# History numerators from split row sums and split value weights, own values one step sooner, and 42 convolution taps moved ahead

## The chip, the cores and the metric

The program runs on the 8 cores of one Trainium2 chip, the same program on every core, each with its own 128 prompt frames and one of the 8 sampled streams. No core waits for another. The metric is the device time of the slowest core, in microseconds (us).

## The reference, cut to what matters

One layer of a streaming encoder: three branches (a matrix memory called mLSTM, a convolution module, an attention over 256 memory tokens), merged by gates, then a feed-forward block. Everything is float32. What the change touches is the numerator of the matrix memory and the depthwise convolution:

```
xn = RMSNorm(x)                        # 1024 channels
q, k, v = xn @ w_in[...]               # 4 heads x 256
num = w_inter * (q @ C_before) + (q k^T * decay) @ v     # C_before: all earlier frames
u = ga * sigmoid(gb)                   # gated linear unit, 1024 channels
c[t] = sum over w = 0..30 of conv_w[w] * u[t - 30 + w] + conv_b
```

A core doesn't carry the memory C through the earlier frames. It takes the 896 frames that aren't its own (the history), forms scores between its own queries and those frames, weighs them by decay (P), and needs P times the values v of the history. As v = xn_hist @ W_v, the product is taken as (P @ xn_hist) @ W_v: first the row sums U = P @ xn_hist (for 4 heads 1024 channels x 128 frames each), then the history numerator of head h as U_h times the value weights of that head (1024 x 256).

## The kernel before, in words

All operands lie with channels on the 128 partitions, as 8 tiles (KT = 8). Weights are streamed in units of 128 x 1024 floats (512 KB) through a ring of 11 places, `w_raw`; SyncE issues the load of unit u once unit u - 11 has been used up (`w_used`, L415). `w_low` is the same memory as `w_raw` under another name: a unit can be overwritten in place by the low part of itself. TensorE runs through the units in a fixed order, written out by hand, and the other engines have their own written order; only semaphores tie them.

Two kinds of product occur. A plain float32 product appears in the trace as two MATMUL rows (and two weight loads) for one call. A product in the rounded form, fp32r, is one row; to keep the precision an operand X is split as X_hi = round(X) and X_lo = X - X_hi, and X times Y is taken as three products: hi times hi, lo times hi, hi times lo. The scores of the history (`hist_scores`, L635) and the row sums (`hist_rows`, L649) are already formed in this way, with 512 columns each. In the trace the names of an fp32r tile tell the two apart, and the shape column calls both f32.

The stages around the change, in the order of TensorE:

- the gated stage: 16 units of the gated linear unit, GLU0 to GLU0+15, 176 columns a call (L508). ScalarE takes each result out (L961, L965) and VectorE multiplies a pair (`glue`, L1390) into `ext`, the input of the convolution.
- own queries and keys, then turned queries, then `hist_scores` for 7 tiles of history with VectorE splitting tiles and rows beside it.
- `hist_rows(k)` for k = 0..7: 21 calls each, into PSUM bank 2 + k % 2. ScalarE copies each result to `U_X` (L1046), and from k = 2 on TensorE waits until the copy of k - 2 has been made (`u_read`).
- for each head h: `head_values(h)`, the values of the core's own frames, 16 calls of 144 columns in banks 0 and 1 (L683), which VectorE copies to `v_T` (L1551); then `hist_values(h)`, 8 float32 calls of 256 columns with `U_X` as the weights of the array and the value weights moving (L695), and one small product (L698). Behind head 1's own values stand the small products of `decays` (L718). ScalarE takes each numerator out (`keep_inter`, L1050).
- the units of the cross-attention queries and the output gate, with the rest of the attention work between them.

The convolution is done on VectorE: 8 channel tiles x 31 taps = 248 instructions (NTAP), each `c_out = ext * tap + c_out` over 174 columns (L1477; the first tap of a tile is L1474). `conv(first, last)` issues taps by number, and its calls are spread by hand over the stages: 36 behind the gated stage, some beside the queries, keys and scores, 85 beside `hist_rows` and 42 beside the heads. A layer norm over the channels follows (`ln_total`, L1524). VectorE and ScalarE work strictly in their written order.

Of the kernel before, what the change touches and what calls it, by code (L numbers as in the profile page):

```python
# [164 lines left out]
def trunk(nc, a, o):  # L165
    ctx = ExitStack()
    with ctx:
# [57 lines left out]
        U_X = sb("U_X", [P, KT, H, P], F32, s_R)  # L225
# [23 lines left out]
        sb("A_room", [P, KT, HIST + H * P])  # L249
        q_lo = sb("q_lo", [P, KT, H, P], F32R)  # L250
# [41 lines left out]
        s_U.close()  # L292
        s_at = ExitStack()
# [12 lines left out]
        s_num.close()  # L306
        s_t = ExitStack()
# [25 lines left out]
        w_gained = sem("w_gained")  # L333
        n_sq, n_red, n_col, n_var, n_pow, n_diag, n_bc, n_scl, s_done, halved = (
# [37 lines left out]
        def wait_loaded(eng, u):  # L372

            eng.wait_ge(w_loaded[raw_slot(u)], 16 * (u // RAW + 1))

# [28 lines left out]
        def _(sp):  # L404
# [42 lines left out]
            for u in range(RAW, NU):  # L447
# [3 lines left out]
                load_w(u)  # L451
                if u == GLU0 + 14:

                    sp.wait_ge(own_dve, KT)
                    sp.dma_start(o["mem_k"], mk_T[:, :, 0:MEM_OWN]).then_inc(mem_stored, 16)
                    sp.wait_ge(own_act, KT)
                    sp.dma_start(o["mem_v"], mv[0:MEM_OWN, 0]).then_inc(mem_stored, 16)
                    sp.dma_start(ext[:, :, NH + OWNP:S_IN], a["state_conv"]).then_inc(ext_loaded, 16)
# [37 lines left out]
        def _(pe):  # L496
# [142 lines left out]
            def hist_rows(k):  # L639

                if k >= 2:
                    pe.wait_ge(u_read, k - 1)
# [26 lines left out]
            def head_tile(h, k):  # L669

                return raw(V0 + 2 * h + k // 4).rearrange("p k c -> p (k c)").rearrange("p (k c) -> p k c", k=4)[:, k % 4]
# [15 lines left out]
            def hist_values(h):  # L687

                if h == 0:
                    pe.wait_ge(u_read, KT)  # L690
                    pe.wait_ge(p_sum, HT)
                if h > 1:
                    pe.wait_ge(inter_read, h - 1)
                for k in range(KT):
                    last = nc.tensor.matmul(PS[:, 2 + h % 2, 0:DH], U_X[:, k, h], head_tile(h, k), start=k == 0, stop=k == KT - 1)  # L695
# [46 lines left out]
            for k in range(KT):  # L742
                hist_rows(k)
            for h in range(H):
                head_values(h)
# [177 lines left out]
        def _(act):  # L923
# [116 lines left out]

            for k in range(KT):
# [4 lines left out]
                nc.scalar.activation(U_X[:, k].rearrange("p h c -> p (h c)"), PS[:, 2 + k % 2, :], ACT.Copy, scale=cols[:, V_MIX, k:k + 1]).then_inc(u_read, 1)  # L1046
# [32 lines left out]

            keep_inter(0)  # L1080
            keep_inter(1)
            decay_exp()
# [171 lines left out]
        def _(dve):  # L1254
# [138 lines left out]

            def chunk_steps(u):
# [24 lines left out]
            for u in range(Q0):  # L1419
# [5 lines left out]
                elif u >= GLU0 and (u - GLU0) % 2:  # L1425
                    glue((u - GLU0) // 2)

# [40 lines left out]
            def conv(first, last):  # L1468

                for i in range(first, min(last, NTAP)):  # L1470
                    w, k = i % (2 * CW) // 2, i // (2 * CW) * 2 + i % 2
                    src = ext[:, k, NH - CB + w:NH - CB + w + C_LEN]
                    if w == 0:
                        steps.mark(nc.vector.tensor_scalar(c_out[:, k], src, taps[:, k, 0:1], cols[:, V_CB, k:k + 1], ALU.mult, ALU.add))  # L1474
                    else:
                        steps.wait(1)
                        steps.mark(nc.vector.scalar_tensor_tensor(out=c_out[:, k], in0=src, scalar=taps[:, k, w:w + 1],  # L1477
                                                                  in1=c_out[:, k], op0=ALU.mult, op1=ALU.add))


            dve.wait_ge(ext_loaded, 16)
            dve.wait_ge(glu_done, KT)
            chain = {1: gate_read, 4: log_sigmoid, 5: mask, 6: sum_forget, 7: less_b, 8: all_gates, 9: all_maximum, 10: maxima, 11: ends, 12: exponents}
            conv_at = {2: 36, 3: 40, 13: 44, 14: 48, 15: 52}
            conv(0, 36)
# [11 lines left out]
            for k in range(KT):  # L1497
# [3 lines left out]
                conv(56 + 2 * k, 58 + 2 * k)  # L1501

            gate_columns()
            for t in range(HT):
# [10 lines left out]
                conv(72 + 7 * t, 79 + 7 * t)  # L1515
            row_subtract(HT - 2)
            row_subtract(HT - 1)
            conv(121, 206)
# [29 lines left out]
            for h in range(H):  # L1548
# [3 lines left out]
                conv(206 + 12 * h, 218 + 12 * h)  # L1552
# [355 lines left out]
```

## Time and profile before

| | us |
|---|---|
| median of 3 runs | 626.23 (625.67 to 626.25) |
| the profiled execution's own time | 625.73 |
| its span, first to last instruction, slowest core | 623.9 |
| spans of the 8 cores | 621.4 to 623.9 |

The profile shows the slowest core of one execution. PE is TensorE's matmuls, PEld its weight loads, DVE VectorE, ACT ScalarE, SPq the queue of SyncE, which issues the DMAs. The execution's own time is 1.8 us longer than the span: starting and ending lie outside it. Durations below come from this one execution, which is 0.5 us under the median of the three.

| engine | busy us | share |
|---|---|---|
| PE | 603.5 | 97% |
| DVE | 266.3 | 43% |
| ACT | 127.8 | 20% |

The row of a matmul lasts longer than the time until the next one may start, since matmuls are pipelined; what a matmul costs in a dense stretch is the distance between starts.

### The profile page before, as it was taken

The page shows a single profiled execution, that of the slowest core. Times are in us where ns is not written, and L with a number is a line of the kernel's source. Part 1 is how long each engine was busy: PE and PEld are TensorE (multiplying, and loading weights), DVE is VectorE, ACT ScalarE, POOL GpSimd, SP SyncE. Part 2 cuts the span into 40 slices and gives each one's busy share as a digit, 9 for nine tenths or more (in the row PEclk, how much of TensorE's full clock was granted, in tenths as well). Part 3 has the DMA queues.
Part 4 walks back from the last instruction along what each step waited for, and adds up shares of the span by engine and source line. Part 5 has one row for each costly group of instructions (what it writes and reads, how often), then busy time and mean ns, then how long its engine had stood idle before and what let it go on. Part 6 is the DMA issues. An engine that isn't in the chain of part 4 may idle for free.

```text
span 623.9 us, 10601 instructions; the slowest of 8 cores (621.4 to 623.9 us)
## 1 busy us (share of the span) xinstructions
PE 603.5 (97%) x4392; PEld 569.6 (91%) x4392; DVE 266.3 (43%) x733; ACT 127.8 (20%) x296; POOL 18.7 (3%) x44
## 2 busy tenths in 40 slices
PE   3999999999989999999999999999999999999995
PEld 2889999999978887899987889999999999999995
DVE  3242221759848889825564321111113722222003
ACT  4103311231423331110247320000012200001000
POOL 3000000000000000000000000000001000000000
PEclk9999999999999999999999999999999999999998
DMA  8996787347376000064694466688988778878821
GB/s 237 307 312 195 264 246 215 98 143 266 135 145 175 2 0 1 1 239 152 199 343 148 130 209 206 214 267 271 304 265 276 238 264 279 273 269 268 269 101 38
DMA packets 39184, 124.19 MB, mean 199 GB/s; under 512 B 9272, under 2 KB 9912, under 8 KB 38624
## 3 DMA queue, kind: packets, MB, share of 16 engines
q1 hardware_dynamic: 39136, 123.51, 62.8%
q8 instruction: 35, 0.57, 0.4%
q14 instruction: 13, 0.11, 0.1%
HBM read 121.21 MB, written 2.28 MB: 198 GB/s over the span
## 4 chain that ended last, share of the span: by engine, by line
PE 94%; DVE 3%; DMA 1%; ACT 1%; issue 1%; SPq 0%; DVEq 0%
PE PS L508 47%; PE PS L913 7%; PE PS L635 6%; PE PS L649 6%; PE PS L522 5%; PE PS L531 5%; PE PS L683 3%; PE PS L587 2%; PE PS L618 2%; PE PS L695 2%; PE PS L666 2%; DMA w_raw<-in_weights 1%; PE PS L820 1%; PE PS L844 1%; PE PS L808 1%
## 5 line engine op out<-in xcount | busy, mean ns | idle before, releaser
L508 PE MATMUL PS<-A_own,w_raw 128*128 128x144 f32 (+1 forms) x1152 | 155.6, 293 | 0.0
L508 PEld LDWEIGHTS PS<-A_own,w_raw 128*128 128x128 f32 x1152 | 150.4, 190 | 1.6 <-issue 1.5
L508 PE MATMUL PS<-f_op,w_raw 128*128 128x144 f32 x704 | 87.0, 286 | 0.0
L508 PEld LDWEIGHTS PS<-f_op,w_raw 128*128 128x128 f32 x704 | 86.5, 190 | 0.4 <-issue 0.2
L1477 DVE SCALAR_TENSOR_TENSOR c_out<-ext,taps,c_out 128x174 f32<-128x174 f32 x240 | 76.7, 393 | 0.0
L913 PE MATMUL PS<-G_op,w_raw 128*128 128x144 f32 x352 | 43.3, 286 | 0.0
L913 PEld LDWEIGHTS PS<-G_op,w_raw 128*128 128x128 f32 x352 | 43.2, 190 | 0.0
L1676 DVE SCALAR_TENSOR_TENSOR ga<-g_th,PS 128x144 f32<-128x144 f32 x24 | 7.3, 304 | 81.1 <-PE PS L508 81.1
L522 PE MATMUL PS<-A_mem,w_raw 128*128 128x256 f32 x128 | 31.5, 406 | 10.5 <-DMA w_raw<-in_weights 10.5
L522 PEld LDWEIGHTS PS<-A_mem,w_raw 128*128 128x128 f32 x128 | 25.7, 205 | 14.3 <-issue 10.5
L531 PE MATMUL PS<-w_raw,A_mem 128*128 128x128 f32 x256 | 29.7, 277 | 0.0
L531 PEld LDWEIGHTS PS<-w_raw,A_mem 128*128 128x128 f32 x256 | 29.0, 192 | 0.1
L1695 DVE TENSOR_SCALAR y_o<-PS,cols 128x144 f32<-128x144 f32 x16 | 5.9, 368 | 50.8 <-ACT l_sq L1163 50.8
L1146 ACT ACTIVATE g_th<-PS 128x144 f32<-128x144 f32 x24 | 7.0, 290 | 92.1 <-PE PS L508 92.1
L635 PE MATMUL PS<-q_hi,x_hi 128*128 128x512 f32 x56 | 22.7, 406 | 1.6 <-DVE q_lo L1499 1.6
L649 PE MATMUL PS<-P_hi,R_hi 128*128 128x512 f32 x56 | 22.4, 400 | 0.2 <-DVE w_low L1466 0.2
L649 PE MATMUL PS<-P_lo,R_hi 128*128 128x512 f32 x56 | 22.2, 396 | 0.0
L635 PE MATMUL PS<-q_hi,x_lo 128*128 128x512 f32 x56 | 22.1, 395 | 0.0
L635 PE MATMUL PS<-q_lo,x_hi 128*128 128x512 f32 x56 | 22.1, 394 | 0.0
L649 PE MATMUL PS<-P_hi,w_low 128*128 128x512 f32 x56 | 22.0, 394 | 0.0
L1191 ACT ACTIVATE f_th<-ga 128x144 f32<-128x144 f32 x22 | 7.1, 323 | 70.4 <-DVE ga L1760 70.4
L1760 DVE TENSOR_TENSOR ga<-PS,rms 128x144 f32<-128x144 f32 x22 | 6.8, 307 | 33.8 <-PE PS L508 33.8
(265 smaller groups left out, 764.2 us busy)
## 6 DMA issues: line engine op xcount, KB each, us to landing
w_raw<-in_weights SPq DMA_DIRECT2D x202, 512.0 KB, 4.7
w_raw<-in_x_rows SPq DMA_DIRECT2D x8, 512.0 KB, 7.9
A_hist<-in_x_chunks SPq DMA_DIRECT2D x7, 512.0 KB, 5.3
x_in<-in_x_chunks SPq DMA_DIRECT2D x3, 512.0 KB, 6.8
C_S<-in_state_c SPq DMA_DIRECT2D x1, 1028.0 KB, 9.5
out_state_s<-C_S SPq DMA_DIRECT2D x1, 1028.0 KB, 7.0
cache_kT<-in_cache_k SPq DMA_DIRECT2D x1, 1024.0 KB, 12.7
cache_v<-in_cache_v SPq DMA_DIRECT2D x1, 1024.0 KB, 11.9
```

What stands on the lines that cost most here:

```text
L508: last = nc.tensor.matmul(out_tile(out_no(u), width), raw(u)[:, k], moving(k), start=k == 0, stop=k == KT - 1)
L522: last = nc.tensor.matmul(PS[:, bank(u), 0:MEM], raw(u)[:, k], A_mem[:, k], start=k == 0, stop=k == KT - 1)
L531: last = nc.tensor.matmul(PS[:, bank(u), P * z:P * (z + 1)], A_mem[:, k, P * z:P * (z + 1)], raw(u)[:, k], start=k == 0, stop=k == KT - 1)
L587: last = nc.tensor.matmul(PS[0:n, slice_bank(t), cols_], x, (w_state_g if t < HT else w_state_in)[:, k, cols_], start=k == 0, stop=k == KT ...
L618: last = nc.tensor.matmul(PS[:, 4 + k % 4, P * h:P * (h + 1)], raw(WK0 + 2 * h + z)[:, k], q_T[:, 2 * h + z, 0:P], start=z == 0, stop=z == 1)
L635: last = nc.tensor.matmul(PS[:, t % 2, :], x[:, t % 2, k], q[:, k].rearrange("p h c -> p (h c)"), start=k == 0 and i == 0, stop=k == KT - ...
L649: last = nc.tensor.matmul(PS[:, 2 + k % 2, :], x, p[:, t].rearrange("p h c -> p (h c)"), start=t == 0 and i == 0, stop=t == HT - 1 and i == 2)
L666: last = nc.tensor.matmul(y_tile(k), raw(RO0 + r)[:, k], v_all[:, r - 1 if r else HT], start=r == 0 and k % 3 == 0, stop=r == HT and k in ...
L683: last = nc.tensor.matmul(out_tile(n, NOWN), head_tile(h, k)[:, P * c:P * (c + 1)], A_own[:, k, NH:NCOL], start=k == 0, stop=k == KT - 1)
L695: last = nc.tensor.matmul(PS[:, 2 + h % 2, 0:DH], U_X[:, k, h], head_tile(h, k), start=k == 0, stop=k == KT - 1)
L913: last = nc.tensor.matmul(out_tile(n, NOWN), raw(u)[:, j], G_op[:, k], start=k == 0, stop=k == FT - 1)
L1477: steps.mark(nc.vector.scalar_tensor_tensor(out=c_out[:, k], in0=src, scalar=taps[:, k, w:w + 1], in1=c_out[:, k], op0=ALU.mult, op1=ALU.add))
```

## The change

Four parts. First, the history numerators: ScalarE writes the row sums rounded, `U_hi`, where it wrote `U_X`, and VectorE forms `U_lo` from PSUM and `U_hi`; ScalarE makes a rounded copy of each value unit (`value_split`, into `vw_hi_a` for head 0 and two turning places `vw_hi_b` for the others), and VectorE overwrites the unit in place with its low part (`value_low`). `hist_values` takes three fp32r products per channel tile, 24 calls of 256 columns in place of 8 float32 calls of 256. The second wait of `hist_rows` is now for `U_lo` (`u_low`).

Second, because a value unit is overwritten before its history product, the own values of head h + 1 are formed ahead of the history product of head h.

Third, the taps: 42 of the 248 are issued in the gated stage, 7 behind each `glue` from the third pair on, and every later `conv` call has its numbers shifted; 72 instead of 85 stand in the `hist_rows` stage, 9 behind each `U_lo`, and 13 instead of 42 beside the heads.

Fourth, the load of the convolution state (`ext`) is issued three units sooner, and ScalarE's `decay_exp` stands behind the first numerator instead of the second.

The diff, cut to its core:

```diff
...
@@ -372,6 +382,14 @@
             eng.wait_ge(w_loaded[raw_slot(u)], 16 * (u // RAW + 1))
+        def by_head(unit):
+            return unit.rearrange("p k c -> p (k c)").rearrange("p (k c) -> p k c", k=KT // 2)
+        def value_high(h):
+            return vw_hi_b[:, (h - 1) % 2] if h else vw_hi_a
@@ -449,13 +467,14 @@
                 load_w(u)
+                if u == GLU0 + 11:
+                    sp.dma_start(ext[:, :, NH + OWNP:S_IN], a["state_conv"]).then_inc(ext_loaded, 16)
                 if u == GLU0 + 14:
...
                     sp.dma_start(o["mem_v"], mv[0:MEM_OWN, 0]).then_inc(mem_stored, 16)
-                    sp.dma_start(ext[:, :, NH + OWNP:S_IN], a["state_conv"]).then_inc(ext_loaded, 16)
                 if u == GLU0 + 6:
@@ -639,7 +658,7 @@
                 if k >= 2:
-                    pe.wait_ge(u_read, k - 1)
+                    pe.wait_ge(u_low, k - 1)
                 for t in range(HT):
@@ -668,7 +687,7 @@
-                return raw(V0 + 2 * h + k // 4).rearrange("p k c -> p (k c)").rearrange("p (k c) -> p k c", k=4)[:, k % 4]
+                return by_head(raw(V0 + 2 * h + k // 4))[:, k % 4]
@@ -689,10 +708,15 @@
                     pe.wait_ge(p_sum, HT)
+                    pe.wait_ge(u_low, KT)
                 if h > 1:
...
                 for k in range(KT):
-                    last = nc.tensor.matmul(PS[:, 2 + h % 2, 0:DH], U_X[:, k, h], head_tile(h, k), start=k == 0, stop=k == KT - 1)
+                    if k % 4 == 0:
+                        pe.wait_ge(vw_low, 2 * h + k // 4 + 1)
+                    w_hi, w_lo = value_high(h)[:, k], by_head(w_low[:, raw_slot(V0 + 2 * h + k // 4)])[:, k % 4]
+                    for i, (u, w) in enumerate(((U_hi, w_hi), (U_lo, w_hi), (U_hi, w_lo))):
+                        last = nc.tensor.matmul(PS[:, 2 + h % 2, 0:DH], u[:, k, h], w, start=k == 0 and i == 0, stop=k == KT - 1 and i == 2)
                     if k % 4 == 3:
@@ -741,8 +765,10 @@
                 hist_rows(k)
+            head_values(0)
             for h in range(H):
-                head_values(h)
+                if h + 1 < H:
+                    head_values(h + 1)
                 if h == 1:
@@ -1038,12 +1064,26 @@
+            def value_split(h):
+                if h == 0:
+                    act.wait_ge(sx_done, HT)
+                if h == 1:
+                    act.wait_ge(w_used, V0)
+                if h == 3:
+                    act.wait_ge(inter_done, 2)
+                for b in range(2):
+                    wait_loaded(act, V0 + 2 * h + b)
+                    nc.scalar.copy(value_high(h)[:, 4 * b:4 * b + 4], by_head(raw(V0 + 2 * h + b))).then_inc(vw_high, 1)
             for k in range(KT):
...
                     act.wait_ge(w_used, V0)
-                nc.scalar.activation(U_X[:, k].rearrange("p h c -> p (h c)"), PS[:, 2 + k % 2, :], ACT.Copy, scale=cols[:, V_MIX, k:k + 1]).then_inc(u_read, 1)
+                nc.scalar.activation(U_hi[:, k].rearrange("p h c -> p (h c)"), PS[:, 2 + k % 2, :], ACT.Copy, scale=cols[:, V_MIX, k:k + 1]).then_inc(u_read, 1)
+                if k == 3:
+                    value_split(0)
@@ -1077,9 +1117,12 @@
+            value_split(1)
+            value_split(2)
             keep_inter(0)
+            decay_exp()
             keep_inter(1)
-            decay_exp()
+            value_split(3)
             keep_inter(2)
@@ -1391,6 +1434,18 @@
+            def conv(first, last):
+                for i in range(first, min(last, NTAP)):
+                    w, k = i % (2 * CW) // 2, i // (2 * CW) * 2 + i % 2
+                    src = ext[:, k, NH - CB + w:NH - CB + w + C_LEN]
+                    if w == 0:
+                        steps.mark(nc.vector.tensor_scalar(c_out[:, k], src, taps[:, k, 0:1], cols[:, V_CB, k:k + 1], ALU.mult, ALU.add))
+                    else:
+                        steps.wait(1)
+                        steps.mark(nc.vector.scalar_tensor_tensor(out=c_out[:, k], in0=src, scalar=taps[:, k, w:w + 1],
+                                                                  in1=c_out[:, k], op0=ALU.mult, op1=ALU.add))
             def chunk_steps(u):
@@ -1424,6 +1479,12 @@
                     glue((u - GLU0) // 2)
+                    if u > GLU0 + 3:
+                        if u == GLU0 + 5:
+                            dve.wait_ge(ext_loaded, 16)
+                            dve.wait_ge(const_loaded, 16 * 6)
+                            dve.wait_ge(glu_done, 2)
+                        conv(7 * (u - GLU0 - 5) // 2, 7 * (u - GLU0 - 3) // 2)
@@ -1465,24 +1526,11 @@
-            def conv(first, last):
...
-            dve.wait_ge(ext_loaded, 16)
             dve.wait_ge(glu_done, KT)
             chain = {1: gate_read, 4: log_sigmoid, 5: mask, 6: sum_forget, 7: less_b, 8: all_gates, 9: all_maximum, 10: maxima, 11: ends, 12: exponents}
-            conv_at = {2: 36, 3: 40, 13: 44, 14: 48, 15: 52}
-            conv(0, 36)
+            conv_at = {2: 78, 3: 82, 13: 86, 14: 90, 15: 94}
+            conv(42, 78)
             for c in range(2 * KT):
@@ -1498,7 +1546,7 @@
                                                in1=q_hi[:, k].rearrange("p h c -> p (h c)").bitcast(F32), op0=ALU.mult, op1=ALU.subtract).then_inc(q_low, 1)
-                conv(56 + 2 * k, 58 + 2 * k)
+                conv(98 + 2 * k, 100 + 2 * k)
@@ -1512,10 +1560,21 @@
                     row_subtract(t - 2)
-                conv(72 + 7 * t, 79 + 7 * t)
+                conv(114 + 7 * t, 121 + 7 * t)
             row_subtract(HT - 2)
             row_subtract(HT - 1)
-            conv(121, 206)
+            for k in range(KT):
+                dve.wait_ge(u_read, k + 1)
+                nc.vector.scalar_tensor_tensor(out=U_lo[:, k].rearrange("p h c -> p (h c)"), in0=PS[:, 2 + k % 2, :], scalar=cols[:, V_MIX, k:k + 1],
+                                               in1=U_hi[:, k].rearrange("p h c -> p (h c)").bitcast(F32), op0=ALU.mult, op1=ALU.subtract).then_inc(u_low, 1)
+                conv(163 + 9 * k, 172 + 9 * k)
+            def value_low(h):
+                for b in range(2):
+                    dve.wait_ge(vw_high, 2 * h + b + 1)
+                    nc.vector.tensor_tensor(by_head(w_low[:, raw_slot(V0 + 2 * h + b)]), by_head(raw(V0 + 2 * h + b)),
+                                            value_high(h)[:, 4 * b:4 * b + 4].bitcast(F32), ALU.subtract).then_inc(vw_low, 1)
@@ -1549,7 +1608,8 @@
                     nc.vector.tensor_copy(v_T[:, 2 * h + c], out_tile(out_no(V0 + 2 * h, c), NOWN)).then_inc(own_dve, 1)
-                conv(206 + 12 * h, 218 + 12 * h)
+                value_low(h)
+                conv(235 + 4 * h, 239 + 4 * h)
                 if h == 2:
...
             steps.wait()
```

How the order changes on TensorE at the heads. Before, from the last row-sum product to the second head's history product (L649 `hist_rows`, L683 own values, L695 history numerators in float32, L718 decays):

```order
L649 MATMUL PS<-P_hi,w_low 128x512
L683 MATMUL PS<-A_own,w_raw 128x144 x16
L695 MATMUL PS<-w_raw,U_X 128x256 x8
L698 MATMUL PS<-ones,P_sum 128x1
L683 MATMUL PS<-A_own,w_raw 128x144 x16
L718 MATMUL PS<-m_rows,sel 128x128 x4
L718 MATMUL PS<-m_rows,sel 16x16 x4
L695 MATMUL PS<-w_raw,U_X 128x256 x8
```

The same place now (L668 row sums, L702 own values, L719 history numerators, of which the first three of 24 are shown for head 0 and for head 1):

```order
L668 MATMUL PS<-P_hi,w_low 128x512
L702 MATMUL PS<-A_own,w_raw 128x144 x32
L719 MATMUL PS<-vw_hi_a,U_hi 128x256
L719 MATMUL PS<-vw_hi_a,U_lo 128x256
L719 MATMUL PS<-w_low,U_hi 128x256
...
L722 MATMUL PS<-ones,P_sum 128x1
L702 MATMUL PS<-A_own,w_raw 128x144 x16
L742 MATMUL PS<-m_rows,sel 128x128 x4
L742 MATMUL PS<-m_rows,sel 16x16 x4
L719 MATMUL PS<-vw_hi_b,U_hi 128x256
```

The own values of heads 0 and 1 now follow each other with nothing between them, and each later head's own values stand one history product sooner.

VectorE from the end of the scores to the first layer-norm sum. Before (L1466 low parts of the rows, L1474 and L1477 taps, L1551 own values out of PSUM, L1534 decays):

```order
L1466 TENSOR_TENSOR w_low<-w_raw,R_hi 128x1024 x2
L1477 SCALAR_TENSOR_TENSOR c_out<-ext,taps,c_out 128x174 x3
L1474 TENSOR_SCALAR c_out<-ext,taps,cols 128x174 x2
L1477 SCALAR_TENSOR_TENSOR c_out<-ext,taps,c_out 128x174 x60
L1474 TENSOR_SCALAR c_out<-ext,taps,cols 128x174 x2
L1477 SCALAR_TENSOR_TENSOR c_out<-ext,taps,c_out 128x174 x18
L1551 COPY v_T<-PS 128x144 x2
L1477 SCALAR_TENSOR_TENSOR c_out<-ext,taps,c_out 128x174 x12
L1551 COPY v_T<-PS 128x144 x2
```

Now, the last two of the eight steps of the row sums and what follows them (L1568 `U_lo`, L1446 taps, L1610 own values, L1576 low parts of the value weights):

```order
L1568 SCALAR_TENSOR_TENSOR U_lo<-PS,cols,U_hi 128x512
L1446 SCALAR_TENSOR_TENSOR c_out<-ext,taps,c_out 128x174 x9
L1568 SCALAR_TENSOR_TENSOR U_lo<-PS,cols,U_hi 128x512
L1446 SCALAR_TENSOR_TENSOR c_out<-ext,taps,c_out 128x174 x9
L1610 COPY v_T<-PS 128x144 x2
L1576 TENSOR_TENSOR w_low<-w_raw,vw_hi_a 128x1024 x2
L1446 SCALAR_TENSOR_TENSOR c_out<-ext,taps,c_out 128x174 x4
L1610 COPY v_T<-PS 128x144 x2
L1576 TENSOR_TENSOR w_low<-w_raw,vw_hi_b 128x1024 x2
```

Where one run of taps that waits for nothing stood before head 0's copies, there is now a run of 9 behind the last `U_lo`, which itself waits for the last row sum.

ScalarE at the heads, now (L1084 row sums, L1077 rounded value weights, L1090 numerators, L1117 decays; before, it had the numerators and the decays alone):

```order
L1084 ACTIVATE U_hi<-PS,cols 128x512 x4
L1077 CAST vw_hi_a<-w_raw 128x1024 x2
L1084 ACTIVATE U_hi<-PS,cols 128x512 x4
L1077 CAST vw_hi_b<-w_raw 128x1024 x4
L1090 ACTIVATE num<-PS,gate_cols 128x257
L1117 ACTIVATE decay<-decay,gate_cols 128x128 x4
L1117 ACTIVATE decay_s<-decay_s,gate_cols 16x16 x4
L1090 ACTIVATE num<-PS,gate_cols 128x257
L1077 CAST vw_hi_b<-w_raw 128x1024 x2
```

The rounded weights of heads 1 and 2 are made ahead of the first numerator, those of head 3 behind the second, whose place they take over.

## Rows read from the trace of the kernel before

**Rows 1.** Part 1 of the page: each engine's busy time, share and instructions.

```profile
PE 603.5 (97%) x4392; PEld 569.6 (91%) x4392; DVE 266.3 (43%) x733; ACT 127.8 (20%) x296; POOL 18.7 (3%) x44
```

**Rows 2.** Waits of TensorE, whole span: who for whom, us, times, longest.

```profile
PE PS L522 <- DMA w_raw<-in_weights: 10.5, 1, 10.5
PE PS L635 <- DVE q_lo L1499: 1.6, 1, 1.6
PE PS L788 <- DVE v L1574: 0.4, 1, 0.4
```

**Rows 3.** The chain that ended last, through the heads: start, us, what.

```profile
235.88 35.26 PE PS L649 x150
271.14 3.92 PE PS L683 x32
275.06 3.45 PE PS L695 x16
278.51 0.12 PE PS L698 x2
278.63 4.03 PE PS L683 x32
282.66 1.37 PE PS L718 x16
284.03 3.65 PE PS L695 x16
...
302.99 2.07 PE PS L508 x16
```

**Rows 4.** Timeline of TensorE in the row sums: start, us, instruction.

```profile
263.28 0.40 PE L649 MATMUL PS<-P_hi,R_hi 128*128 128x512 f32 x1
...
265.61 0.40 PE L649 MATMUL PS<-P_lo,R_hi 128*128 128x512 f32 x1
```

**Rows 5.** Groups by shape, weight loads: weights' shape; busy us, mean ns of one.

```profile
L695 PEld LDWEIGHTS PS<-w_raw,U_X 128*128 128x128 f32 x64 | 11.9, 190 | 1.5
L649 PEld LDWEIGHTS PS<-P_lo,R_hi 128*128 128x128 f32 x56 | 10.6, 188 | 2.3
L797 PEld LDWEIGHTS PS<-C_S,q_T 128*16 128x16 f32 x16 | 1.4, 96 | 2.3 <-issue 0.9
```

**Rows 6.** Granted clock by stretch: PE, PEld, DVE, ACT, POOL busy, PEclk, DMA share, GB/s.

```profile
236.60:266.20 29.60, 29.60 (x129) 23.87 (x128) 25.52 (x83) 4.13 (x6) 0.00 (x0) 1.00 0.00 1
```

**Rows 7.** Timeline of VectorE and ScalarE around the heads.

```profile
256.44 5.68 DVE L1477 SCALAR_TENSOR_TENSOR c_out<-ext,taps,c_out 128x174 f32<-128x174 f32 x18
271.18 0.69 ACT L1046 ACTIVATE U_X<-PS,cols 128x512 f32<-128x512 f32 x1 [4.21 <-PE PS L649]
273.14 0.31 DVE L1551 COPY v_T<-PS 128x144 f32<-128x144 f32 x1 [11.02 <-PE PS L683]
```

**Rows 8.** Groups by shape, VectorE and ScalarE: busy us, mean ns of one, idle before.

```profile
L1499 DVE SCALAR_TENSOR_TENSOR q_lo<-PS,cols,q_hi 128x512 fp32r<-128x512 f32 x8 | 6.0, 750 | 2.8 <-ACT q_hi L1025 2.8
L1466 DVE TENSOR_TENSOR w_low<-w_raw,R_hi 128x1024 fp32r<-128x1024 f32 x7 | 8.4, 1218 | 0.0
L1034 ACT CAST R_hi<-w_raw 128x1024 fp32r<-128x1024 f32 x7 | 7.3, 1046 | 0.0
```

**Rows 9.** Timeline of VectorE in and behind the gated stage.

```profile
97.89 0.41 DVE L1390 SCALAR_TENSOR_TENSOR ext<-gb,ga 128x160 f32<-128x160 f32 x2 [4.36 <-ACT gb L965]
102.99 1.28 DVE L1411 TENSOR_TENSOR w_state_g<-w_state_in,cols 128x1088 f32<-128x1088 f32 x1
107.50 0.41 DVE L1390 SCALAR_TENSOR_TENSOR ext<-gb,ga 128x160 f32<-128x160 f32 x2 [2.85 <-ACT gb L965]
112.20 0.41 DVE L1390 SCALAR_TENSOR_TENSOR ext<-gb,ga 128x160 f32<-128x160 f32 x2 [4.29 <-ACT gb L965]
129.33 0.31 DVE L1488 COPY q_T<-PS 128x144 f32<-128x144 f32 x1 [5.40 <-PE PS L508]
```

**Rows 10.** ScalarE at the decays of head 2, and the load of `ext` with its landing.

```profile
296.65 1.28 ACT L1077 ACTIVATE decay<-decay,gate_cols 128x128 f32<-128x128 f32 x4 [8.34 <-DVE decay_s L1534]
297.83 0.89 ACT L1077 ACTIVATE decay_s<-decay_s,gate_cols 16x16 f32<-16x16 f32 x4
...
DMA to landing us min/median/max: 5.3/5.3/5.3
```

More of the change, by code:

```diff
@@ L224, in trunk @@
         R_hi = sb("R_hi", [P, HT, KT, P], F32R, s_R)
-        U_X = sb("U_X", [P, KT, H, P], F32, s_R)
+        U_hi = sb("U_hi", [P, KT, H, P], F32R, s_R)
         s_R.close()
@@ L249, in trunk @@
         sb("A_room", [P, KT, HIST + H * P])
+        s_ul = ExitStack()
+        U_lo = sb("U_lo", [P, KT, H, P], F32R, s_ul)
+        s_ul.close()
         q_lo = sb("q_lo", [P, KT, H, P], F32R)
@@ L292, in trunk @@
         s_U.close()
+        s_vh = ExitStack()
+        vw_hi_b = sb("vw_hi_b", [P, 2, KT, DH], F32R, s_vh)
+        s_vh.close()
         s_at = ExitStack()
@@ L306, in trunk @@
         s_num.close()
+        s_va = ExitStack()
+        vw_hi_a = sb("vw_hi_a", [P, KT, DH], F32R, s_va)
+        s_va.close()
         s_t = ExitStack()
@@ L333, in trunk @@
         w_gained = sem("w_gained")
+        u_low, vw_high, vw_low = sem("u_low"), sem("vw_high"), sem("vw_low")
         n_sq, n_red, n_col, n_var, n_pow, n_diag, n_bc, n_scl, s_done, halved = (
@@ L1466, in row_subtract @@
                 nc.vector.tensor_tensor(w_low[:, raw_slot(RO0 + 1 + t)], raw(RO0 + 1 + t), R_hi[:, t].bitcast(F32), ALU.subtract).then_inc(row_low, 1)
-            def conv(first, last):
[L1470 to L1478, printed above, removed]
-            dve.wait_ge(ext_loaded, 16)
             dve.wait_ge(glu_done, KT)
             chain = {1: gate_read, 4: log_sigmoid, 5: mask, 6: sum_forget, 7: less_b, 8: all_gates, 9: all_maximum, 10: maxima, 11: ends, 12: exponents}
-            conv_at = {2: 36, 3: 40, 13: 44, 14: 48, 15: 52}
-            conv(0, 36)
+            conv_at = {2: 78, 3: 82, 13: 86, 14: 90, 15: 94}
+            conv(42, 78)
             for c in range(2 * KT):
```

## The prediction

> **What bounds the kernel now.** I read the page's part 1 first: TensorE is busy for 97% of the span, VectorE for 43% and ScalarE for 20% [rows 1], so an instruction of VectorE or ScalarE costs time only where TensorE has to wait for it. Next the waits of TensorE: apart from the first weights (10.5 us) there is 1.6 us for the low parts of the queries and pieces of 0.4 us and less [rows 2]; none lies at the heads. Then the chain of waits at the heads: it runs without a gap through TensorE's own rows, from the row sums to the first query unit of the cross-attention at 302.99 [rows 3]. The change is thus worth what it takes off TensorE's rows there, less what TensorE comes to wait for. In these rows the history numerators are four stretches of 3.45 us (one of them 3.65, behind the small decays), 8 calls each, or 0.431 us a call. The reader should also see the clock: granted 1.00 in the row sums, the higher level of 2.4 GHz, while fp32r products run one behind the other [rows 6].
>
> **Part one, the history numerators on TensorE.** Each head loses 8 float32 calls (3.45 us) and gets 24 fp32r calls of 256 columns. No row shows fp32r at 256 columns; all 336 such calls have 512. These start 0.233 us apart: 263.28 to 265.61 is ten calls [rows 4]. Bounds: from below 0.1165 us, if the whole distance shrinks with the columns; from above 0.233, if something that doesn't depend on columns sets it. Between the ends: 512 columns at 2.4 GHz, one a cycle, are 0.213 us, so 0.0195 us of the 0.233 is left over. If that rest belongs to each call, a call of 256 costs 0.1067 + 0.0195 = 0.126 us. The float32 rows speak for a fixed rest and not a share: 3.92 us for 32 rows of 144 columns is 0.1225 and 3.45 for 16 rows of 256 is 0.2156 [rows 3], over 0.120 and 0.2133 by cycles a rest of 2.5 and 2.3 ns, the same at both lengths. I take 0.126: 24 x 0.126 = 3.02 us, 0.43 saved a head, 1.7 us in all. At the ends: 2.80 us a head (2.6 saved in all) and 5.59 (8.6 lost).
>
> The weight load is what could set a floor, since three are now made where a float32 call made two. Its row lasts 190 ns for 128 columns of weights in float32, 188 in fp32r, and 96 for 16 columns [rows 5]: the same work in both forms, and 94 ns for 112 columns, so some 107 ns of it grow with columns. That is below 0.126.
>
> The Trainium skill, page "TensorE: Matmul & The Clock Gate", section "What overlaps and what doesn't", speaks against this: a weight load lies beside a running matmul only where the two use different row groups, and here every load takes all rows. By that rule a call would be load plus matmul, an estimate of 0.107 + 0.107 = 0.213 us, 5.1 us a head, and the part would lose 6.6 us. The trace disagrees at 512 columns, where the sum would be 0.320 us and 0.233 is measured [rows 4].
>
> **Part two, the order at the heads, and the stall I expect.** Own values of head 1 now start right behind those of head 0, in the same banks 0 and 1, and so wait for VectorE's copy of head 0's first half. Before, VectorE stood idle for 11.02 us ahead of that copy [rows 7]. Now it is busy: the last row sum ends at 271.14, ScalarE writes U_hi from 271.18 to 271.87 [rows 7], U_lo follows (0.75 us like q_lo [rows 8], about 0.70 until the next may start) to 272.6, then 9 taps. Taps follow each other at 0.3125 us (18 in 5.68 us, the last one's 0.39 included [rows 7]), so 2.9 us, to 275.45; the copy takes 0.31, to 275.75. Head 0's own values end at 275.06 [rows 3]. TensorE waits 0.7 us. This is the one new wait I forecast; of the run of 9 taps, two or three more or fewer would move it by 0.3 us each.
>
> The rest of VectorE's chain keeps ahead. With the times of this forecast: value_low(0) is two of 1.22 us [rows 8], 276.0 to 278.4, wanted at 279.8 when head 1's own values end. Head 1's copies and low parts run from about 279.8 to 282.8, wanted at 288.3 behind own values of head 2 and the decays. Head 3 is the tightest: the decay sums end near 291.7 (before, at 296.6), ScalarE's exponentials take 2.1 us [rows 10], the second numerator 0.5, and only then come the two casts of head 3, 1.05 each [rows 8], to 296.4. The first low part is there at 296.9, the second at 298.1; the product of head 3 wants the first at 298.5 and the second half 1.5 us after. A margin of 1.6 us, and if that cover is gone TensorE waits for the difference.
>
> **Part three, beside the row sums.** A row sum takes 21 x 0.233 = 4.9 us. VectorE's step is now U_lo 0.70 and 9 taps 2.9, with 0.75 for ScalarE ahead of it: 4.35 us, under 4.9. TensorE's wait is for the step before last, so it stays free by over 3 us. ScalarE's two casts of head 0 (2.1 us) fall between row sums 3 and 4, in an idle stretch of some 4 us. Cost nothing.
>
> **Part four, the gated stage.** 7 taps (2.25 us) behind a pair's glue fit into the 4.36 us that VectorE waits for the next pair [rows 9]. The narrow place is behind the pair of 102.66: taps to 105.3, then the gains from 102.99 to about 104.6 [rows 9] become 105.3 to 107.0, with the next pair at 107.50. Behind the last pair (112.20) stand 7 + 36 taps, 13.5 us, to 126.1, and the first query copy is due at 129.33 [rows 9]. Nothing is late. The load of `ext` goes out near 75 instead of near 85, lands in 5.3 us [rows 10], and is wanted at 88.7; the weights behind it are ten units ahead. Nothing. From the queries to the end of the scores the number of taps in each place is as before, so the 1.6 us wait and the entry into the row sums stay as they are.
>
> **The sum.** -1.7 (numerators) + 0.7 (bank wait) = -1.0 us. The profiled execution took 625.73, so 624.7 for it; the median of the runs is 0.5 above that execution, which gives 625.2. A change within 0.2% (1.25 us) is what a measurement of this kernel can't tell from none, so my point lies just inside it.
>
> **The rivals.**
> Proportional call: fp32r at 256 columns costs 0.1165 to 0.12 us. The 0.0195 of rest would then be a rate, such as one operand being read a little slower than the array runs; against it stand the float32 rests, for it that fp32r has a rest eight times as large as float32 with the same loads. Saves 2.6 - 0.7 = 1.9: 624.3.
> Load-bound call, the case on the other side: the load of a call starts when the matmul before it starts, and if it has to be over before its own matmul begins, the distance is the load's 0.188 to 0.190 us [rows 5]. At 512 columns this is hidden, so those rows can't refute it; what speaks against it are float32 rows at 0.1225 us apart with loads of the same 190 ns. It decides from 0.137 us a call on (13.1 us left for 96 calls after the stall); at 0.19 it costs 96 x 0.19 - 13.8 + 0.7 = +5.1: 631.3.
> Late low parts: the chain of head 3 (decay sum, exponentials, numerator, casts, low part) slips by more than its 1.6 us, or head 0's own copy is later than I have it. For it speaks that six steps on two engines follow each other; against it each length is from a row. It costs about 1 us: 626.2, no change.
> No stall: if VectorE's 9 taps end sooner, or the bank is free, 1.7 remains: 624.5.
>
> **How the numbers follow.** Forecast as summed 0.42; proportional 0.29; load-bound, anywhere from 0.137 to 0.233 us, 0.13; late low parts 0.11; no stall 0.05. Faster by over 0.2% (below 624.98): proportional 0.28, no stall 0.04, and a fifth of my own case, whose range is 624.7 to 625.7, 0.08: 0.40. Slower (over 627.48): load-bound above 0.154 us a call, 0.11, and late low parts at their worst 0.05: 0.16. The rest, 0.44, within. The range is 623.8 to 627.8: the lower end is the proportional call with 0.5 of scatter, the upper leaves out most of the load-bound case.
>
> **What would show it.** Each step has its place in the new profile: L719 rows 0.126 us apart and 3.0 us a head (right), or 0.117, or 0.19. One wait of TensorE in the waits, L702 for VectorE's copy of `v_T`, about 0.7 us, once. No wait of L719 for `w_low`. VectorE idle ahead of each glue still above zero, and ahead of the first `q_T` copy about 3 us. The first query unit of the cross-attention at 302.0 instead of 302.99. My forecast is wrong in its main step if the distance of L719 is off 0.126 by more than 0.01, and in its second if no such wait, or one over 1.2 us, stands at the own values of head 1.

## The result, and the profile after

Over 20 runs of each, the changed kernel takes 624.76 us (median) and the kernel before 626.02: 1.26 us less, a ratio of 0.998 with a 95% interval of 0.9974 to 0.9987. A second series of the changed kernel on another chip gave 0.9974 (0.9962 to 0.9986). The gain is small and real, and lies at the 0.2% that separates "faster" from "within".

In 44 of the 46 runs of the kernels without the run of 9 taps and in all 6 of the kernel with the old order of own values (and, in the same series, in 24 of 51 runs of the kernel before and 1 of 12 of the changed one) some cores, mostly 0 and 1, were granted a mean clock of 0.95 or less and the run took 20 us and more longer, so these kernels are judged by the cores granted 0.99 or more (the undisturbed ones), by the spans of cores 4 to 7 where all four were such, and by the single runs named.

The page of the changed kernel, part 1 (compare [rows 1]):

```profile
PE 601.4 (97%) x4424; PEld 568.9 (91%) x4424; DVE 281.3 (45%) x749; ACT 135.4 (22%) x304; POOL 18.8 (3%) x44
```

TensorE has 2.1 us less to do with 32 rows more (96 fp32r rows for 64 of float32). VectorE has 15 us more to do and ScalarE 7.6, and TensorE sees of it only one new wait. The waits of TensorE (engine, line, released by whom: us in total, times, longest):

```profile
PE PS L541 <- DMA w_raw<-in_weights: 10.5, 1, 10.5
PE PS L654 <- DVE q_lo L1547: 1.6, 1, 1.6
PE PS L702 <- DVE v_T L1610: 0.7, 1, 0.7
```

Against [rows 2] one line above 0.2 us is new, and it is the wait for a PSUM bank at head 1's own values (the bank wait from here on). The chain that ended last, through the heads, answers to [rows 3]:

```profile
236.13 35.28 PE PS L668 x150
271.42 0.02 issue
271.44 0.70 ACT U_hi L1084
272.14 0.03 issue
272.16 0.75 DVE U_lo L1568
272.91 2.79 DVE c_out L1446 x9
275.70 0.23 DVE v_T L1610
275.93 0.14 issue
276.07 4.16 PE PS L702 x32
280.23 2.84 PE PS L719 x24
283.06 0.11 PE PS L722 x2
283.18 4.03 PE PS L702 x32
287.21 1.38 PE PS L742 x16
288.58 3.05 PE PS L719 x24
...
295.78 2.86 PE PS L719 x24
298.64 0.12 PE PS L722 x2
298.75 2.94 PE PS L719 x24
301.69 0.12 PE PS L722 x2
301.80 2.07 PE PS L527 x16
```

The reader should see that the chain leaves TensorE behind the last row sum (ScalarE's U_hi, VectorE's U_lo, nine taps, the copy) and then returns for good. From the end of the last row sum (271.42) to the first query unit (301.80) are 30.38 us; before, 31.85. On the eight cores of both executions this stage takes 31.85 before and 30.38 to 30.40 after. So 1.46 us is what the change gives at the place where it acts. The history products went from 14.00 us (3.45 + 3.65 + 3.45 + 3.45) to 11.69 (2.84 + 3.05 + 2.86 + 2.94), 2.31 less, and the two own values of heads 0 and 1 from 7.95 to 8.81, 0.86 more; both lengths are counted from one end of a group of rows to the next. The means of the eight spans differ by 1.24 and the medians of the runs by 1.26. The other 0.2 stands ahead of the heads: the last row sum ends 0.27 later in the mean of the cores, while single cores of one execution differ by 2.5 us there. Nearly all of this lies ahead of the gated stage, which the change doesn't touch: the first matmul starts between 9.1 and 11.0 us, and the first gated unit 60.8 to 62.2 us after it, before and after alike. From there to the end of the last row sum are 198.57 to 198.70 us on the cores before; now it is 198.59 to 198.61 on six cores, 198.71 and 199.01 on the other two.

The distance of fp32r calls of 256 columns, in the timeline of TensorE:

```profile
281.00 0.28 PE L719 MATMUL PS<-w_low,U_hi 128*128 128x256 f32 x1
281.11 0.28 PE L719 MATMUL PS<-vw_hi_a,U_hi 128*128 128x256 f32 x1
...
282.18 0.29 PE L719 MATMUL PS<-vw_hi_a,U_hi 128*128 128x256 f32 x1
```

From 281.00 to 282.18 are ten calls: 0.118 us each, where I had 0.126 (over all the calls of a head 0.1175). The first call after the float32 products costs 0.1 us more (its successor starts 0.20 to 0.23 later at all four heads).

VectorE in the gated stage, answering to [rows 9]:

```profile
102.83 2.26 DVE L1446 SCALAR_TENSOR_TENSOR c_out<-ext,taps,c_out 128x174 f32<-128x174 f32 x7
105.00 1.29 DVE L1466 TENSOR_TENSOR w_state_g<-w_state_in,cols 128x1088 f32<-128x1088 f32 x1
...
107.35 0.41 DVE L1433 SCALAR_TENSOR_TENSOR ext<-gb,ga 128x160 f32<-128x160 f32 x2 [0.68 <-ACT gb L991]
...
129.17 0.31 DVE L1536 COPY q_T<-PS 128x144 f32<-128x144 f32 x1 [3.42 <-PE PS L527]
```

VectorE still waits, 0.68 us at the narrowest pair and 3.42 ahead of the first query copy, so the 42 taps cost nothing there; the times from the first gated unit to the last row sum say the same.

### The profile page after: what moved, and what is told of

It is laid out like the page before. It is cut to its first block, busy times and chain, and to the rows that moved or that the text cites. A ratio compares the mean times of both kernels' runs of the same rounds, so it can differ in the third digit from the quotient of the medians.

```text
span 623.0 us, 10696 instructions; the slowest of 8 cores (620.5 to 623.0 us)
## 1 busy us (share of the span) xinstructions
PE 601.4 (97%) x4424; PEld 568.9 (91%) x4424; DVE 281.3 (45%) x749; ACT 135.4 (22%) x304; POOL 18.8 (3%) x44
## 4 chain that ended last, share of the span: by engine, by line
PE 92%; DVE 3%; DMA 2%; ACT 1%; issue 1%; SPq 0%; DVEq 0%
PE PS L527 46%; PE PS L939 7%; PE PS L654 6%; PE PS L668 6%; PE PS L541 5%; PE PS L550 5%; PE PS L606 2%; PE PS L637 2%; DMA w_raw<-in_weights 2%; PE PS L702 2%; PE PS L719 2%; PE PS L685 2%; PE PS L846 1%; PE PS L870 1%; DVE c_out L1446 1%
## 5 line engine op out<-in xcount | busy, mean ns | idle before, releaser
L1446 DVE SCALAR_TENSOR_TENSOR c_out<-ext,taps,c_out 128x174 f32<-128x174 f32 x240 | 77.9, 394 | 0.0
L668 PE MATMUL PS<-P_hi,R_hi 128*128 128x512 f32 x56 | 22.4, 401 | 0.2 <-DVE w_low L1527 0.2
L668 PE MATMUL PS<-P_lo,R_hi 128*128 128x512 f32 x56 | 22.2, 396 | 0.0
L668 PE MATMUL PS<-P_hi,w_low 128*128 128x512 f32 x56 | 22.0, 394 | 0.0
```

The costliest lines, as they stand in the source:

```text
L668: last = nc.tensor.matmul(PS[:, 2 + k % 2, :], x, p[:, t].rearrange("p h c -> p (h c)"), start=t == 0 and i == 0, stop=t == HT - 1 and i == 2)
```

## The experiments

Seven kernels besides the changed one, which ran once more; two of the seven ran more than once.

**What do the order and the taps give by themselves?** The numerators go back to float32, the rest of the change stays.

```diff
-                    pe.wait_ge(u_low, KT)
...
-                    for i, (u, w) in enumerate(((U_hi, w_hi), (U_lo, w_hi), (U_hi, w_lo))):
-                        last = nc.tensor.matmul(PS[:, 2 + h % 2, 0:DH], u[:, k, h], w, ...)
+                    last = nc.tensor.matmul(PS[:, 2 + h % 2, 0:DH], U_hi[:, k, h], head_tile(h, k), ...)
...
-            value_split(1)
-            value_split(2)
...
-                value_low(h)
```

> The changed kernel with its numerators put back to 8 float32 products a head: no U_lo, no rounded or low value weights. The order of the own values, the place of the taps, the early load of ext and the order of the decays stay as changed. Theory: all of the gain is the rounded products; the order and the taps alone bring nothing and cost nothing, as VectorE is ahead of every wait: 626.0, 1.000 of the kernel before, the stage from the last row sum to the first query unit 31.85 us. Rival: the new order or the earlier taps bring part of the gain (0.3 us or more), then 625.7 or less.

Measured: 0.9997 of the kernel before (0.9986 to 1.0009). The chain through the heads:

```profile
269.74 7.84 PE PS L702 x64
277.58 3.45 PE PS L714 x16
...
301.59 2.07 PE PS L527 x16
```

The stage is 31.85 us, the same as before to the hundredth, and without U_lo ahead of it VectorE's copy comes in time (7.84 us for two heads' own values, no wait). In a row these take 0.11 less than the 7.95 of before, and the numerator of head 3, with no own values ahead of it any more, takes 3.56 instead of 3.45. So the whole gain is the rounded products; the rival falls.

**Is the 0.7 us wait due to the nine taps?** They are moved behind the low parts of the value weights.

```diff
-                conv(163 + 9 * k, 172 + 9 * k)
+                if k < KT - 1:
+                    conv(163 + 9 * k, 172 + 9 * k)
...
-                conv(235 + 4 * h, 239 + 4 * h)
+                conv(*((226, 233), (233, 241), (241, 245), (245, NTAP))[h])
```

> The changed kernel, with the 9 taps behind the last U_lo moved behind the low parts of the value weights (7, 8, 4 and 3 taps at the four heads instead of 4, 4, 4 and 1). Theory: the 0.7 us wait of TensorE at head 1's own values comes from these 9 taps alone; VectorE's copy of head 0 starts at about 273.2 instead of 275.6, the wait is gone, nothing else is late, and the time is 0.7 us below the changed kernel's 624.76, so 624.1 (0.997 of the kernel before). Rival: the wait only moves, to the low parts of a later head or to the queries, and 624.5 or more is measured with a new wait in the waits of TensorE.

> The kernel without the run of 9 taps behind the last U_lo, once more. Its first trace has the stage from the last row sum to the first query unit at 29.44 us against 30.38, 0.94 less. If all of that reaches the end: 623.8, 0.9965 of the kernel before. Rival: the 0.7 us of the wait alone come out, the rest being given back at the queries: 624.1; or nothing: 624.8.

> The kernel without the run of 9 taps, for its time beside the other: 623.9, 0.9966 of the kernel before; the rival, that only the 0.7 us of the named wait reach the end, gives 624.1, and that nothing does 624.8.

The chain of the first of the three (core 5):

```profile
270.96 7.84 PE PS L702 x64
278.80 2.86 PE PS L719 x24
...
300.40 2.07 PE PS L527 x16
```

The wait is gone from the list, and the stage is 29.40 to 29.44 us on the 16 undisturbed cores of the three profiled executions, against 30.39: 0.97 less, where the list had named 0.7. The two own values fall from 8.81 to 7.84, so a wait of 0.7 costs 0.97 with its release and the restart of the array around it. No new wait appears, so the rivals fall. The spans say the same. In the three series the mean span of cores 4 to 7 is 2.4, 2.5 and 2.4 us below that of the kernel before (620.8, 620.6 and 621.3, from 10, 7 and 11 runs), and that of the changed kernel, measured beside the second, is 1.2 below (621.9, from 12 runs). The forecast for the slowest core, 623.9 to 624.1, has one run to it, 623.92, against 624.97 for the changed kernel on that chip. The path is thus shorter by 1.0 to 1.2 us. I don't call this kernel faster as it ran.

**The changed kernel beside them.**

> The changed kernel itself, on the same chip and beside the same runs of the kernel before as the other two of this job: 624.8, 0.998.

Measured 624.97 us, 0.9974 of the kernel before (0.9962 to 0.9986), with its 0.7 us wait again and the same stage of 30.38 to 30.40 us.

**Was it necessary to move the taps?** All of them go back to where they were.

```diff
-                        conv(7 * (u - GLU0 - 5) // 2, 7 * (u - GLU0 - 3) // 2)
...
-            conv(42, 78)
+            conv(0, 36)
...
-                conv(163 + 9 * k, 172 + 9 * k)
+                conv(121 + 11 * k, min(132 + 11 * k, 206))
...
-                conv(235 + 4 * h, 239 + 4 * h)
+                conv(206 + 12 * h, 218 + 12 * h)
```

> The changed kernel with the 248 taps spread as in the kernel before: none in the gated stage, 36 behind it, 85 beside the row sums (11 a step, 8 in the last) and 12, 12, 12, 6 at the heads. Theory: the taps at the heads push the decay sums to about 296.5 and with them the casts and the low parts of head 3, which come some 2.7 us after its product could start; together with a stall of 0.4 at head 1 the time is 2.5 us above the changed kernel, 627.2, and slower than the kernel before by 1.2. Rival: the chain of head 3 has room enough and moving the taps was not needed: within 0.3 of 624.76.

Measured: 1.001 of the kernel before (0.9999 to 1.0022), 626.8 beside 626.1 us, so about 2.0 us above the changed kernel and 0.7 above the old one. The waits and the end of the chain of core 4:

```profile
PE PS L719 <- ACT num L1090: 1.8, 1, 1.8
PE PS L654 <- DVE q_lo L1542: 1.6, 1, 1.6
...
PE PS L702 <- DVE v_T L1605: 0.4, 1, 0.4
```

```profile
292.76 0.60 DVE decay L1588
...
294.80 0.79 ACT decay_s L1117 x4
295.59 0.36 ACT num L1090
295.95 1.88 ACT vw_hi_b L1077 x2
297.83 0.38 ACT num L1090
298.21 0.08 issue
298.29 3.08 PE PS L719 x24
```

This is the chain of head 3 as foreseen, taps, decay sum, exponentials, numerator, casts, but with another last link: ScalarE's numerator of head 2 stands behind the casts and is what releases the product of head 3 (it empties a bank). I had left that step out and put the wait at 2.7; it is 1.8. The stage takes 31.99 to 32.00 us on seven cores, 0.15 more than in the kernel before. On core 7, the slowest, it takes 33.31: behind the same wait of 1.8 us that core's granted clock fell, and the product of head 3 took 4.30 us. Its line of the chain, and that stretch (us, busy of PE, PEld, DVE, ACT, POOL, then the granted clock, DMA share, GB/s):

```profile
299.27 4.30 PE PS L719 x24
```

```profile
299.20:303.50 4.30, 4.23 (x26) 4.26 (x26) 4.27 (x8) 0.00 (x0) 0.00 (x0) 0.67 0.63 188
```

The granted clock is 0.67 there. The rival falls: with the taps at the heads the rounded products gain nothing, and rather lose a little, as the interval only just takes in no change.

**Was it necessary to form own values one step sooner?** The order of before is restored.

```diff
-            head_values(0)
             for h in range(H):
-                if h + 1 < H:
-                    head_values(h + 1)
+                head_values(h)
```

> The changed kernel with the own values of a head directly ahead of its history product, as before the change. Theory: TensorE then waits at every head for VectorE's copy and its first low part, 0.05 + 0.31 + 1.2 = 1.6 us behind own values, 2.1 at head 0 where the taps come first and 0.2 at head 1 where the decays lie between: 5.5 us of waits in place of 0.7, so 4.8 above the changed kernel, 629.5. Rival: the low parts aren't waited for long, since half a unit is enough to start with: under 2 us above.

Where cores 4 to 7 are all undisturbed (four runs) their mean span is 628.3 us, 5.1 above the 623.2 of the kernel before in the same series. The changed kernel is 1.2 below it, so this one is 6.3 above the changed kernel. The waits of core 6:

```profile
PE PS L719 <- DVE w_low L1574: 5.5, 4, 2.1
```

Four waits, 5.5 us in all and 2.1 the longest, as forecast. But the stage grew by 6.8 us on core 6 and not by 4.8. The rest is in the products themselves (chain, the first and the second head):

```profile
276.02 4.60 PE PS L719 x24
...
286.30 3.11 PE PS L719 x24
```

The same product of head 0 on core 2:

```profile
275.88 3.12 PE PS L719 x24
```

Head 0's product takes 4.60 us on core 6 instead of 2.84. The stretches of that time, in the same form, show why:

```profile
271.81:273.93 2.12, 2.12 (x18) 1.91 (x16) 2.12 (x9) 2.12 (x3) 0.00 (x0) 1.00 0.93 253
276.02:279.60 3.58, 3.58 (x17) 3.58 (x18) 2.23 (x5) 0.00 (x0) 0.00 (x0) 0.53 0.85 296
279.62:280.46 0.84, 0.84 (x9) 0.84 (x8) 0.00 (x0) 0.00 (x0) 0.00 (x0) 0.99 0.74 254
```

The timeline of TensorE in the middle one:

```profile
276.02 0.38 PE L719 MATMUL PS<-vw_hi_a,U_hi 128*128 128x256 f32 x1 [2.09 <-DVE w_low L1574]
...
277.06 0.41 PE L719 MATMUL PS<-w_low,U_hi 128*128 128x256 f32 x1
277.27 0.41 PE L719 MATMUL PS<-vw_hi_a,U_hi 128*128 128x256 f32 x1
```

Behind a wait of 2.09 us the granted clock is 0.53, about the lower level of 1.2 GHz, and calls start 0.213 us apart, until it is 0.99 again at 279.62. This isn't so on every core: cores 3, 5, 6 and 7 show it (4.31 to 4.60 us for the product, a stage of 37.2 to 37.3), while cores 2 and 4, with the same waits, stay at 1.00 (3.12 and 3.11 us, a stage of 35.75). So 5.4 us of the growth are the waits with their restarts, 0.6 more than I had, and 1.5 the clock where it fell. Behind the 0.7 us wait of the changed kernel and the 1.6 us wait of the queries it stays at 1.00 on all eight cores.

**What sets the distance of a call?** Two kernels: in one each product is cut into two of 128 columns, in the other the three products of a channel tile are put in another order.

```diff
-                        last = nc.tensor.matmul(PS[:, 2 + h % 2, 0:DH], u[:, k, h], w, ...)
+                        for n in (slice(0, P), slice(P, DH)):
+                            last = nc.tensor.matmul(PS[:, 2 + h % 2, n], u[:, k, h], w[:, n], ...)
```

> The changed kernel with each product of the history numerators cut into two of 128 columns, 48 calls a head. Three ways to read the 0.1175 us that a call of 256 columns takes. A share of the columns alone: 0.059 us a call, no change of time. A fixed rest: 0.073, 3.5 us a head, 2.7 above the changed kernel. A floor by the weight load, of about 0.107 to 0.113 us as in the float32 rows with few columns: 5.3 us a head, 9.9 above, 634.6; then 256 columns are just above the point from which the load decides.

```profile
280.49 5.31 PE PS L720 x48
```

0.1106 us a call of 128 columns, 5.3 us a head, as the reading by the weight load said. The trace of the changed kernel has rows that tell a load from anything else that a call might cost. Eight float32 calls that move two columns only, but load 128 columns of weights, start 0.112 us apart:

```profile
182.74 1.05 PE L625 MATMUL PS<-keep_r,sel 4*128 4x2 f32 x8
```

and the eight small calls of the decays that load and move 16 columns (L742) start 0.025 us apart. So the floor goes with the columns of weights. (It holds for calls in a row: the two calls of L722, 128 columns of weights each, start 0.029 us apart, and the next one 0.112 behind them.) Cores 4 to 7 have a median span of 631.4, 10.2 above the changed kernel. The time of the slowest core was 640.0 us in two runs (ratio 1.0225, 1.0195 to 1.0255), 5 us over the forecast: core 3 was granted 0.83 between 280 and 300 us and 0.92 between 300 and 320, while TensorE was busy all the time. In the second run cores 2 and 5 had a lower clock (0.989 and 0.987 over the whole span, as core 3 in the first) and were the slowest. Why these, the runs don't tell.

The other order of the three products:

```diff
-                    for i, (u, w) in enumerate(((U_hi, w_hi), (U_lo, w_hi), (U_hi, w_lo))):
+                    for i, (u, w) in enumerate(((U_lo, w_hi), (U_hi, w_hi), (U_hi, w_lo))):
```

> The changed kernel with the three products of a channel tile in the order lo times hi, hi times hi, hi times lo, so that two neighbours share the weights of the array (U_hi) and two share the moving operand. If the rest above one column a cycle belongs to changing weights or to changing operands, the distance falls below 0.1175 for the pair that shares them; if it is a rate of the fp32r form, all distances stay at 0.1175 and the time stays at 624.8.

Measured 624.62 us, 0.9981 of the kernel before (0.9969 to 0.9992). The products of the heads take 2.83, 3.04, 2.85 and 2.94 us, within 0.01 of the changed kernel's, and the calls start 0.117 to 0.118 us apart in each of the three places. Neither sharing the array's weights nor sharing the moving operand changes the distance.

**Is another wait of the list worth its name?** On top of the kernel without the run of taps, the first scores wait for the low part of a channel tile at a time.

```diff
                 if t == 0:
-                    pe.wait_ge(q_low, KT)
                     wait_evicted(pe, out_no(WK0 - 1))
...
                 for k in range(KT):
+                    if t == 0:
+                        pe.wait_ge(q_low, k + 1)
```

> The kernel without the run of 9 taps, and with the first history scores waiting for the low parts of the queries one channel tile at a time instead of for all eight at once. Theory: the 1.6 us wait of TensorE ahead of the scores is on the path like the bank wait; seven of eight low parts are there when the turned queries end, so 21 products (4.9 us) cover the last one, the wait is gone and the time is 1.6 below the kernel without the run of taps: 622.2. Rival: VectorE is the later one in the scores stage and takes the 1.6 us back as a wait of the scores for P: 623.8.

> The kernel without the run of 9 taps and with the scores waiting by channel tile, for its time. Its first trace has neither wait, and two undisturbed cores' medians of 619.3 against 620.5 without the second edit. Expected 622.1, 0.994 of the kernel before (within 0.2 us of it).

Of the waits over 0.5 us the first weights alone are left. From the end of the rows ahead of the turned queries to the first query unit of the cross-attention TensorE takes 138.86 us here (median of the undisturbed cores), 140.69 without this edit and 141.67 in the changed kernel: 1.8 for a wait of 1.6. The one undisturbed run took 621.91 us, 0.3 under the forecast, and cores 4 to 7 have a mean span 4.1 us below that of the kernel before (7 runs), where the kernel without this edit had 2.5. The second series had no such run, so its forecast of 622.1 has no measured time; cores 4 to 7 are 4.3 us below the kernel before there (8 runs), against 2.4 without this edit (11 runs). The rival, that VectorE takes it back in the scores, falls. As above this is the shortest path shown and not a kernel proven faster.

## Why the prediction came out as it did

**The call of 256 columns** was mis-sized, and the step that failed is the one between the bounds: "if that rest belongs to each call". The 0.0195 us at 512 columns is not a fixed rest. Two lengths now give a line (two points always do): (0.2328 - 0.1175) / 256 is 0.450 ns a column, and 0.1175 - 256 x 0.450 leaves 2.3 ns, about the rest that float32 has. So the rival "proportional call" was right on this term. The miss is 0.0085 us a call, inside the 0.01 that I had set as a sign of being wrong; that limit was too wide to tell my 0.126 from the rival's 0.117. My argument, that float32 shows a fixed rest, was true of float32 and said nothing of a form that moves a column at every cycle; there the slope of 0.450 ns a column at the higher level is 8% above one column a cycle (0.417), while at the lower level it was 0.213 us for 256 columns, one a cycle exactly. A limit on columns that doesn't follow TensorE's clock would fit all three, and would never bind float32, which takes two cycles for a column. This is argued and not shown, and what such a limit is, these runs don't show.

**The saving** was thus 2.31 us and not 1.7: 24 calls of 0.1175 are 2.82 a head, with 0.1 where the form changes, which I hadn't; and the four stretches of before are 14.00 us, where I had taken four times 3.45.

**The weight load** as no floor at 256 columns was right, and closer than I thought: the floor is 0.1106 to 0.112 and the call 0.1175. The Trainium skill, page "TensorE: Matmul & The Clock Gate", Part 3, "What overlaps and what doesn't", says that a weight load overlaps running matmuls only where the row groups differ. From this I had estimated a call of 0.213 us. The traces disagree: 0.1175 is measured at 256 columns, and 0.1106 at 128, where the same estimate would be 0.16.

**The stall** was at the place, with the cause and the 0.7 us that I gave; its cost was mis-sized: removing it gives 0.97, with restart and release.

**The low parts** came in time. At head 3 the two low parts run from 296.04 and the product starts at 298.6, a margin of some 1.4 us for the first where I had 1.6. But the casts, done at 296.13, were not what the first low part waited for: its cast was done near 295.2 (half of the 1.98 us from 294.15), and VectorE stood until 295.82 before the second copy of head 3's own values, which its order puts ahead. The chain through ScalarE had 0.9 us more room than the margin shows. The experiment with the old taps shows the path through ScalarE that I had described, and one link that I had not: the numerator of head 2 behind the casts.

**Row sums, gated stage, load of `ext`**: nothing, as forecast (198.6 us from the first gated unit to the last row sum, before and after).

**The sum**: -1.7 + 0.7 was forecast, -2.31 + 0.86 measured in the stage, -1.46, of which 1.26 are in the medians (the 0.86 is the 0.97 of the stall less the 0.11 that own values in a row save). Both terms were too small, by 0.6 and by 0.16, and as they have opposite signs the sum is off by 0.46 only; that is partly luck. The forecast of 625.2 also stood on a median of 626.23 from three runs, which came out at 626.02 over twenty: of the 0.44 between 625.2 and 624.76, 0.21 are that. The time of 624.76 lies in the range, between my forecast and the proportional rival, and just past the border that I had set for faster. One number of the rivals was wrong by itself: from 626.23, a load-bound call makes the kernel slower than 627.48 from 0.150 us on, and not from 0.154.

## What to carry to other kernels

A split into three rounded products pays where the moving operand is at least some 256 columns wide: three calls of 0.1175 us against one float32 call of 0.431; at 128 columns three calls of 0.1106 would already cost more than the 0.22 of a float32 call. The gain is only there if the work of splitting is ahead of TensorE in time; here the same products gain nothing (0.7 us slower) with the taps left at the heads, and lose 5.1 with own values left in their old place. Before trusting a wait list, look at what a wait does around it: 0.7 us named cost 0.97, 1.6 cost 1.8, and one of 2.1 cost 1.5 more on four of six cores, by the lower clock behind it.

## What the runs showed of the hardware that I had not expected

- fp32r at the higher level (granted 1.00): 0.233 us for 512 columns, 0.1175 for 256, 0.1106 for 128. At the lower one, 0.213 for 256.
- A wait of 2.09 us was followed by 3.6 us at a granted 0.53 on one core and by 1.00 on two others of the same execution; one of 1.8 us was followed by 4.3 us at 0.67 on one core of eight. Waits of 0.7 and 1.6 us were followed by 1.00 on all.
- Eight calls in a row that load 128 columns of weights and move two start 0.112 us apart; eight that load and move 16 start 0.025 us apart.
- The first fp32r call behind float32 ones costs 0.1 us more, at each of the four heads.
- With calls of 128 columns, TensorE busy throughout and loading weights for each of them, one core of eight was granted 0.83 over 20 us; the other seven had a mean of 0.997 over the span.
